# Decoder trunk on 8 cores: all 22 feed-forward product chunks held before the down projection, its output in the recurrence's scratch; rotary tables per tile; first layer's transfers reordered

### What is the reference?

```python
def rms_norm(x, g):
    xf = x.astype(jnp.float32)
    y = xf * lax.rsqrt(jnp.mean(xf * xf, axis=-1, keepdims=True) + EPS)
    return (y * g.astype(jnp.float32)).astype(x.dtype)
...
def decoder_stack(x, pos, k_bufs, v_bufs, h0s, conv0s,
                  pre_mix_norm, w_in, sinks, conv_w, conv_b, w_a, b_a, w_i, b_i, lam,
                  attn_out_norm, lru_out_norm, w_out, post_mix_norm,
                  pre_ffn_norm, w_gate, w_up, w_down, post_ffn_norm):
    ...
    for l in range(DEPTH):                                   # DEPTH = 4
        hn = rms_norm(x, pre_mix_norm[l])                    # D_MODEL = 1024
        z = hn @ w_in[l]                                     # 512 q, 128 k, 128 v, 512 xb, 512 gate
        q, k, v, xb, gate = jnp.split(z, splits, axis=-1)
        q = rope(q.reshape(B, L, N_Q_HEADS, HEAD_DIM), pos)
        k = rope(k.reshape(B, L, N_KV_HEADS, HEAD_DIM), pos)
        ...
        (windowed attention: 128 keys back, or the cache for the sample rows -> o_att)
        h_seq, hT, nconv = rg_lru(xb, conv0s[l], h0s[l], conv_w[l], conv_b[l],
                                  w_a[l], b_a[l], w_i[l], b_i[l], lam[l])
        o_lru = h_seq * jax.nn.gelu(gate, approximate=True)
        merged = jnp.concatenate([rms_norm(o_att, attn_out_norm[l]),
                                  rms_norm(o_lru, lru_out_norm[l])], axis=-1)
        x = x + rms_norm(merged @ w_out[l], post_mix_norm[l])
        hf = rms_norm(x, pre_ffn_norm[l])
        f = (jax.nn.silu(hf @ w_gate[l]) * (hf @ w_up[l])) @ w_down[l]   # D_FF = 2816
        x = x + rms_norm(f, post_ffn_norm[l])
```

### What does the change do?

- The feed-forward makes all 22 chunks of products first (`H` grows from 11 to 22 chunks) and then runs the down projection: for each output chunk both halves of the weights are summed in one PSUM bank over 22 matmuls. One ScalarE copy moves the result; VectorE's addition is gone.
- `F2` has no storage of its own and is a view of `arena`. ScalarE's copy therefore waits until the recurrence of the next slot is done (its `hg` event).
- The rotary tables have two buffers, one for even and one for odd tiles, and are loaded once per tile, not once per slot.
- First layer: the columns of tile 1 are loaded after the last gate matmul of the first slot; the first `wf` loads wait for the same event; the first four `wm` loads wait for columns of tile 0.
- The copies of the old cache (`sk_old`, `sv_old`, HBM to HBM) are issued at the end of tile 0's attention and not with the recurrence's small loads.

```diff
--- before.py
+++ after.py
@@ -196,7 +196,7 @@
         self.rss = {"m": 0, "l": 0}
         self.rs_of, self.rs_end = {}, {}
         self.norm_of, self.k_of, self.unit_last = {}, {}, {}
-        self.prev_m, self.prev_f = {}, {}
+        self.prev_m, self.prev_f, self.next_m = {}, {}, {}
         self.ao_block, self.block_n = {}, 0
         self.o_end = {}
         self.att_last, self.batch_of, self.on_of = {}, {}, {}
@@ -421,28 +421,29 @@
         self.add("M", "nrs", lo=0, hi=width(t), u=u, **sums, **kw)
 
     def ffn(self, t, l):
-        for hf in range(2):
-            for c in range(11):
-                wg = self.weight("wf", "g", l, 11 * hf + c)
-                tbs = {}
-                for si, (lo, hi) in enumerate(subs_of(t)):
-                    tbs[si] = self.fbs
-                    self.fbs += 1
-                for si, (lo, hi) in enumerate(subs_of(t)):
-                    b = self.hold("f", ("sg", (tbs[si],)))
-                    self.last_group["wf"][wg] = ("g", t, l, hf, c, si)
-                    self.add("F", "g", t=t, l=l, si=si, lo=lo, hi=hi, c=c, hf=hf, w0=wg, tb=tbs[si], bank=b)
-                wu = self.weight("wf", "u", l, 11 * hf + c)
-                for si, (lo, hi) in enumerate(subs_of(t)):
-                    b = self.hold("f", ("h", (t, l, hf, c, si)))
-                    self.last_group["wf"][wu] = ("u", t, l, hf, c, si)
-                    self.add("F", "u", t=t, l=l, si=si, lo=lo, hi=hi, c=c, hf=hf, w0=wu, tb=tbs[si], bank=b)
-            for m in range(8):
+        subs = list(enumerate(subs_of(t)))
+        for c in range(NFF):
+            wg = self.weight("wf", "g", l, c)
+            tbs = {}
+            for si, _ in subs:
+                tbs[si] = self.fbs
+                self.fbs += 1
+            for si, (lo, hi) in subs:
+                b = self.hold("f", ("sg", (tbs[si],)))
+                self.last_group["wf"][wg] = ("g", t, l, c, si)
+                self.add("F", "g", t=t, l=l, si=si, lo=lo, hi=hi, c=c, w0=wg, tb=tbs[si], bank=b)
+            wu = self.weight("wf", "u", l, c)
+            for si, (lo, hi) in subs:
+                b = self.hold("f", ("h", (t, l, c, si)))
+                self.last_group["wf"][wu] = ("u", t, l, c, si)
+                self.add("F", "u", t=t, l=l, si=si, lo=lo, hi=hi, c=c, w0=wu, tb=tbs[si], bank=b)
+        for m in range(8):
+            banks = {si: self.hold("f", ("fa", (t, l, m, si))) for si, _ in subs}
+            for hf in range(2):
                 w = self.weight("wf", "d", l, hf, m)
-                for si, (lo, hi) in enumerate(subs_of(t)):
-                    b = self.hold("f", ("fa" if hf == 0 else "fb", (t, l, m, si)))
+                for si, (lo, hi) in subs:
                     self.last_group["wf"][w] = ("d", t, l, hf, m, si)
-                    self.add("F", "down", t=t, l=l, si=si, lo=lo, hi=hi, c=m, hf=hf, w0=w, bank=b)
+                    self.add("F", "down", t=t, l=l, si=si, lo=lo, hi=hi, c=m, hf=hf, w0=w, bank=banks[si])
 
     def after_ffn(self, t, l):
 
@@ -453,11 +454,12 @@
         slots = [(2 * s + tt, l) for s in range(2) for l in range(DEPTH) for tt in range(2)]
         self.add("M", "setup")
         self.add("M", "x_in", t=0)
-        self.add("M", "x_in", t=1)
         before = None
         for t, l in slots:
             self.prev_m[t, l] = before
             self.prev_f[t, l] = before
+            if before is not None:
+                self.next_m[before] = (t, l)
             if l > 0:
                 self.after_ffn(t, l - 1)
             elif t >= 2:
@@ -469,6 +471,8 @@
             if t % 2 == 0:
                 self.add("WM", "wl_in", t=t, l=l)
             self.head(t, l)
+            if (t, l) == (0, 0):
+                self.add("M", "x_in", t=1)
             self.lru(t, l)
             self.attention(t, l)
             self.out(t, l)
@@ -596,9 +600,9 @@
 ACT_SIGS = ["cexp", "c8", "esink", "sq", "sq0", "nln", "rstd", "xb", "gate", "cv0", "uc", "th", "ax", "rt", "pexp", "v32",
             "fa", "asq", "aln", "ars", "at", "ft"]
 DVE_SIGS = ["prm", "c8b", "act", "ta", "res", "cv", "a2", "iu", "bt", "h0f", "scan", "hl", "hg", "v", "pm", "dd", "rd", "ao",
-            "sg", "h", "fb", "on", "sh", "rc", "rs", "kv", "qk"]
+            "sg", "h", "on", "sh", "rc", "rs", "kv", "qk"]
 POOL_SIGS = ["init", "vo", "pad", "carry", "zs"]
-DMA_SIGS = ["d_prm", "d_msk", "d_idn", "d_rope", "d_gain", "d_wl", "d_xs", "d_h0", "d_kc", "d_vc", "d_sko",
+DMA_SIGS = ["d_prm", "d_msk", "d_idn", "d_rope0", "d_rope1", "d_gain", "d_wl", "d_xs", "d_h0", "d_kc", "d_vc", "d_sko",
             "d_svo", "d_vout", "d_kout", "d_cs", "d_hs", "d_hp", "d_cp", "d_ys"]
 DMA_SIGS += ["d_%s%d_%d" % (n, i, c) for n in ("x", "y") for i in range(2) for c in range(8)]
 DMA_SIGS += ["d_wm%d" % i for i in range(NWM)] + ["d_wf%d" % i for i in range(NWF)]
@@ -654,13 +658,12 @@
         x = sb("x", [128, 8, 1104])
         act = sb("act", [128, 8, 1104], BF16)
         F1 = sb("F1", [128, 8, 600])
-        F2 = sb("F2", [128, 8, TW])
-        H = sb("H", [128, 11, TW], BF16)
+        H = sb("H", [128, NFF, TW], BF16)
         QKt = sb("QKt", [128, 5, TW], BF16)
         vsb = sb("vsb", [128, 6, 2, VP], BF16)
         wsl = {"wm": [sb("wm%d" % i, [128, 8 * 128], BF16) for i in range(NWM)],
                "wf": [sb("wf%d" % i, [128, 11 * 128], BF16) for i in range(NWF)]}
-        rope = sb("rope_sb", [128, 2, TW])
+        ropes = [sb("rope0", [128, 2, TW]), sb("rope1", [128, 2, 512])]
         prm = sb("prm_sb", [128, DEPTH, 80])
         c8 = sb("c8", [128, DEPTH, 24])
         q25 = sb("q25", [128, 1])
@@ -691,6 +694,7 @@
         ssq = sb("ssq", [128, 8])
         ar = sb("ar", [128, 8])
         arena = sb("arena", [128, 8 * TW])
+        F2 = arena[:, :].rearrange("p (c n) -> p c n", c=8)
         xs = sb("xs", [128, 4, NSEQ, 7])
         h0s = sb("h0s", [128, 4, NSEQ])
         hl = [sb("hl%d" % c, [128, 1]) for c in range(4)]
@@ -908,13 +912,15 @@
                         ins = mm(P[s.bank.bank][:, 0:n], w[:, kc, :], act[:, kc, XC(s)], kc == 0, kc == 7)
                     ins.then_inc(S["mm"].h, S["mm"].tick("out", t, l, s.c, si))
                 elif s.kind in ("g", "u"):
-                    dense(s, weight("wf", s.w0, 8), ("pre2", t, l), s.kind, t, l, s.hf, s.c, si)
+                    dense(s, weight("wf", s.w0, 8), ("pre2", t, l), s.kind, t, l, s.c, si)
                 elif s.kind == "down":
                     w = weight("wf", s.w0, 11)
-                    bank_free(s.bank)
+                    if s.hf == 0:
+                        bank_free(s.bank)
                     for kc in range(11):
-                        q.wait_ge(S["h"], S["h"].at(t, l, s.hf, kc, si))
-                        ins = mm(P[s.bank.bank][:, 0:n], w[:, kc, :], H[:, kc, s.lo:s.hi], kc == 0, kc == 10)
+                        hc = 11 * s.hf + kc
+                        q.wait_ge(S["h"], S["h"].at(t, l, hc, si))
+                        ins = mm(P[s.bank.bank][:, 0:n], w[:, kc, :], H[:, hc, s.lo:s.hi], hc == 0, hc == NFF - 1)
                     ins.then_inc(S["mm"].h, S["mm"].tick("d", t, l, s.hf, s.c, si))
 
         def act_program(steps):
@@ -951,7 +957,7 @@
                         src = x[:, c, XC(s)]
                     elif s.what == "post2":
                         for sj in range(len(subs_of(t))):
-                            q.wait_ge(S["fb"], S["fb"].at(t, l, c, sj))
+                            q.wait_ge(S["fa"], S["fa"].at(t, l, c, sj))
                         src = F2[:, c, lo:hi]
                     else:
                         q.wait_ge(S["lg"], S["lg"].at(plan.k_of[t, l, 3], 1))
@@ -1093,15 +1099,14 @@
                     else:
                         ins.then_inc(S["sq0"].h, S["sq0"].tick(s.u))
                 elif s.kind == "g":
-                    q.wait_ge(S["mm"], S["mm"].at("g", t, l, s.hf, c, si))
+                    q.wait_ge(S["mm"], S["mm"].at("g", t, l, c, si))
                     if s.tb >= 2:
                         q.wait_ge(S["h"], S["h"].at("f", s.tb - 2))
                     fn(tmpf[s.tb % 2][:, 0:n], P[s.bank.bank][:, 0:n], AF.Tanh, scale=0.5).then_inc(S["ft"].h, S["ft"].tick(s.tb))
-                elif s.kind == "down" and s.hf == 0:
-                    q.wait_ge(S["mm"], S["mm"].at("d", t, l, 0, c, si))
-                    before = plan.prev_f[t, l]
-                    if before is not None:
-                        q.wait_ge(S["res"], S["res"].at(plan.norm_of["post2", *before], 7))
+                elif s.kind == "down" and s.hf == 1:
+                    q.wait_ge(S["mm"], S["mm"].at("d", t, l, 1, c, si))
+                    beside = plan.next_m.get((t, l), (t, l))
+                    q.wait_ge(S["hg"], S["hg"].at(plan.k_of[beside[0], beside[1], 3]))
                     copy(F2[:, c, lo:hi], P[s.bank.bank][:, 0:n]).then_inc(S["fa"].h, S["fa"].tick(t, l, c, si))
 
         def pt_free(q, k):
@@ -1231,7 +1236,8 @@
```

(34 more changed lines are left out.)

### What does the profiler show before the change?

How to read it: one execution, slowest core, us unless ns; L and a number is a source line. 1 busy time by engine, 2 the same in 40 slices (tenths; PEclk the granted TensorE clock), 3 DMA queues, 4 the chain that set the end, 5 groups by cost and what they waited for, 6 DMA issues and landing times.

```text
span 3239.6 us, 58274 instructions; the slowest of 8 cores (3215.9 to 3239.6 us)
## 1 busy us (share of the span) xinstructions
PE 2916.0 (90%) x17597; PEld 1390.3 (43%) x17928; DVE 2020.7 (62%) x3788; ACT 1728.7 (53%) x2991; POOL 741.8 (23%) x1443
## 2 busy tenths in 40 slices
PE   3579998899999999999988879999999999999997
PEld 1334444344444444444444334444444444444443
DVE  2665585575675846758546546676757576757553
ACT  2556345465464654656526536474756566565721
POOL 1112222122221222212222222222222222222221
PEclk8689998999999999999999989999999999999999
DMA  9568888687887878877798698788998889989797
GB/s 159 73 82 126 117 130 124 99 131 116 132 121 132 132 110 137 129 108 124 107 167 140 102 170 130 122 137 134 139 143 143 132 137 146 147 129 137 114 165 132
DMA packets 270875, 417.77 MB, mean 129 GB/s; under 512 B 84656, under 2 KB 88752, under 8 KB 270512
## 3 DMA queue, kind: packets, MB, share of 16 engines
q0 software_dynamic: 208928, 375.67, 76.4%
q1 hardware_dynamic: 61648, 38.35, 5.4%
HBM read 779.52 MB, written 18.12 MB: 246 GB/s over the span
## 4 chain that ended last, share of the span: by engine, by line
PE 63%; DVE 13%; issue 9%; ACT 7%; DMA 6%; SPq 1%; DVEq 0%; another core or an unknown queue 0%; ACTq 0%; POOL 0%; POOLq 0%
PE P L763 63%; ACT L926 2%; DMA wm<-w_out_u 2%; DVE tmpf L1121 2%; DVE act L1121 2%; ACT rstd_m L926 2%; DVE F L1121 2%; DVE arena L1121 1%; DMA x<-xT_in 1%; DVE arena L1216 1%; DMA wm<-w_in_u 1%; DMA xs<-stc 1%; DMA yT<-x 1%; DVE tmpa L1117 1%; DVE tmpa L1238 1%
## 5 line engine op out<-in xcount | busy, mean ns | idle before, releaser
L763 PE MATMUL P<-act,wf 128*128 128x512 bf16 (+1 forms) x6908 | 1351.1, 346 | 90.9 <-DVE tmpf L1121 68.2
L763 PEld LDWEIGHTS P<-act,wf 128*128 128x128 bf16 x7040 | 592.5, 99 | 750.3 <-issue 147.8
L763 PE MATMUL P<-act,wm 128*128 128x512 bf16 (+1 forms) x3285 | 644.5, 348 | 47.2 <-DMA wm<-w_out_u 21.2
L763 PE MATMUL P<-H,wf 128*128 128x512 bf16 (+1 forms) x3452 | 662.9, 343 | 6.2 <-DMA wf<-w_down_u 1.4
L1121 DVE SCALAR_TENSOR_TENSOR tmpf<-tmpf,P 128x512 f32<-128x512 f32 (+1 forms) x440 | 259.7, 591 | 353.8 <-ACT tmpf L926 353.3
L763 PEld LDWEIGHTS P<-act,wm 128*128 128x128 bf16 x3360 | 289.8, 100 | 372.8 <-issue 74.3
L763 PEld LDWEIGHTS P<-H,wf 128*128 128x128 bf16 x3520 | 294.7, 98 | 320.2 <-issue 11.1
L926 ACT ACTIVATE tmpf<-P 128x512 f32<-128x512 f32 (+1 forms) x440 | 228.6, 524 | 315.5 <-PE P L763 299.5
L930 ACT COPY F<-P 128x512 f32<-128x512 f32 (+2 forms) x400 | 204.1, 512 | 310.2 <-PE P L763 303.0
L1343 POOL DMA_DIRECT2D wf<-w_up_u x352 | 186.3, 529 | 702.8 <-PE P L763 681.5
L926 ACT ACT_TABLE_LOAD x248 | 318.2, 1283 | 52.3 <-PE P L763 37.0
(11 more groups left out here) (108 smaller groups left out, 2400.6 us busy)
## 6 DMA issues: line engine op xcount, KB each, us to landing
wf<-w_gate_u POOLq DMA_DIRECT2D x352, 256.0 KB, 4.9
wf<-w_up_u POOLq DMA_DIRECT2D x352, 256.0 KB, 4.9
wf<-w_down_u POOLq DMA_DIRECT2D x256, 352.0 KB, 6.6
wm<-w_in_u POOLq DMA_DIRECT2D x224, 256.0 KB, 5.5
wm<-w_out_u POOLq DMA_DIRECT2D x128, 256.0 KB, 5.5
yT<-x SPq DMA_DIRECT2D x32, 256.0 KB, 7.9
x<-xT_in SPq DMA_DIRECT2D x24, 256.0 KB, 19.4
rope_sb<-rope SPq DMA_DIRECT2D x12, 512.0 KB, 8.2
```

The costliest lines, as they stand in the source:

```text
L763: return nc.tensor.matmul(out, lhsT=lhsT, rhs=rhs, start=start, stop=stop)
```

### How long did it take before?

| | |
|---|---|
| time, median of 3 runs | 3274.32 us (3242.04 to 3654.43) |
| time of the profiled execution | 3240.6 us |
| its span (slowest core) | 3239.6 us; all cores 3215.9 to 3239.6 us |
| TensorE (PE) busy | 2916.0 us, 90% |
| VectorE (DVE) busy | 2020.7 us, 62% |
| ScalarE (ACT) busy | 1728.7 us, 53% |
| GpSimd (POOL) busy | 741.8 us, 23% |
| mean granted TensorE clock | 0.963 |
| all packets moved by DMA | 417.77 MB, mean 129 GB/s |

### What happened to the run time?

Run time went up by 1.2%.

| | before | after |
|---|---|---|
| median | 3258.18 us (4 runs, the three of above among them) | 3308.49 us (3284.96 to 3689.17, 4 runs) |
| ratio to before | 1 | 1.0125, 95% interval 1.0074 to 1.0176 |
| span of the profiled execution, median of the 8 cores | 3228.5 us | 3268.1 us |
| VectorE busy, profiled core | 2020.7 us | 1925.7 us |

The medians also hold executions in which one die ran at a lower clock; the ratios leave such executions out. The change made the kernel slower, clear of noise, by about 40 us (1.0125 of 3240), and the median lies above the predicted range of 3180 to 3270 us.

What follows compares the result with a forecast made beforehand. The prediction took TensorE to bound the kernel: 3274 us minus 20 for the start, minus 15 for VectorE, and about 15 less for the median standing above an undisturbed run, gave 3224 us, with 3180 to 3270 us in 8 cases of 10.

Steps and rivals of the forecast that it cites:

- VectorE loses 94.4 us of additions and 15 to 20 us of that come back.: Steady part: with 94.4 us of VectorE additions gone, TensorE waits less for feed-forward banks and squares, perhaps 15 to 20 us gained.
- The recurrence beside gate and up chunks alone "costs some of this".: Steady part: the recurrence beside gate and up chunks alone, VectorE already 0.9 busy, costs an unsized part of VectorE's gain.
- The output projection gets the light down projection beside it.: Steady part: the output projection was to run beside the light down projection; no size of its own was given.
- The copy's new wait on the recurrence does not bind.: Around 2100 us: the recurrence ended at 2160 us, the down projection would begin near 2190 us, so the wait should not bind.
- The strongest case for slower in the prediction: Crowded by gate and up work, the recurrence ends late; down copies wait, TensorE loses 5 to 8 us in 15 slots: about 3300 us.
- The start gains 18 to 25 us.: First 80 us: with other transfers put off, small convolution state and rotary table come some 20 us earlier, gaining 18 to 25 us.
- The median before stands above the profiled execution, so take 15 us off.: Whole kernel: the profiled execution at 3240.6 us shows the median above an undisturbed run, so about 15 us less.

### Why was the prediction wrong: the price of the down projection's new place was set too low?

**The main cause.** The kernel took 1.0125 of the time before (1.0074 to 1.0176) because the feed-forward now makes all 22 product chunks ahead of the down projection. In the order before, half of the down projection ran beside the next slot's recurrence: TensorE was fed for 20 us there by matmuls that ask ScalarE and VectorE for nothing until 11 of them are summed. Now that stretch is filled with gate and up chunks, each of which needs a tanh on ScalarE and two operations on VectorE before its PSUM banks are free. Two kernels with equal ScalarE and VectorE operations, one with two halves (it leaves the first half's down output out of the result) and one with all 22 held, both with the old order of transfers, took 0.9946 (0.9927 to 0.9965) and 1.0200 (1.0167 to 1.0233) of the kernel before: the order costs 2.5%, about 82 us by these ratios and 66 us in the profiled executions. With VectorE's gate step left out of both they took 0.9748 and 0.9782, and with tanh, gate step and all but 8 columns of the product left out 0.9609 and 0.9616. From the end of tile 2's first slot to the end of its last one ("tiles 2 and 3" in what follows, six slots) the order cost 31, 23 and 5 us in these three pairs. The loss goes away with the vector work, so it is neither the matmuls' order by itself nor the weights' arrival. What of it is ScalarE's and what VectorE's was not separated: the gate step alone took 8 of the 31 us away there, tanh and product together the next 18.

**How the crowded stretch costs 24 us in tiles 2 and 3 (31 us at equal work).** Between the two kernels with equal work, from the first projection of the mixer to the end of its recurrence, VectorE went from 0.76 to 0.85 busy, ScalarE from 0.63 to 0.70 and TensorE from 0.973 to 0.937. (In the kernel before, VectorE was 0.75 and ScalarE 0.70 busy there.) The timeline of the changed kernel has the pattern in each of these six slots (start, us, instruction, idle before it); first TensorE,

```profile
2342.67 2.75 PE L767 MATMUL P<-act,wf 128*128 128x512 bf16 x12
...
2347.79 0.38 PE L767 MATMUL P<-sql,ones 128*128 128x512 bf16 x1 [1.94 <-ACT sql L932]
2349.73 0.59 PE L767 MATMUL P<-act,wf 128*128 128x512 bf16 x1 [1.56 <-DVE tmpf L1126]
```

and then what ScalarE and VectorE did meanwhile:

```profile
2344.75 1.28 ACT L932 ACT_TABLE_LOAD   x1
...
2346.04 1.08 ACT L932 ACTIVATE tmpf<-P 128x512 f32<-128x512 f32 x2
2346.80 1.28 DVE L1221 TENSOR_TENSOR_SCAN arena<-arena,hl 128x512 f32<-128x512 f32 x1 [0.17 <-DVE arena L1122]
2347.01 0.63 ACT L932 ACTIVATE sql<-F 128x512 bf16<-128x512 f32 x1
2347.66 1.28 ACT L932 ACT_TABLE_LOAD   x1
...
2348.90 0.68 DVE L1126 SCALAR_TENSOR_TENSOR tmpf<-tmpf,P 128x512 f32<-128x512 f32 x1
```

TensorE's last gate or up group ended at 2345.42 us and filled the third of its three feed-forward banks. ScalarE, behind a table load, begins the two tanh at 2346.04 us and does them ahead of the square that TensorE's norm sum waits for. VectorE goes through scan, copy and the recurrence's product (1.28, 0.15 and 0.69 us) before it comes to the gate step, although both tanh were done 1.8 us earlier. The gate step ends at 2349.58 us and TensorE goes on at 2349.73, so an earlier square would only have made the second gap longer: part of the time that is put down to `sql` belongs to the full banks. Within the second of these gaps of 1.94 and 1.56 us, at 2348.8 us, the granted clock of TensorE fell to its lower level (1.2 instead of 2.4 GHz) for 6.8 us, which costs up to 3.4 us more; on most cores it fell for 3.4 us around the same pair of gaps, which costs half as much. From the end of tile 1's last slot on, the waits on `sql` rose from 3.2 to 14.4 us, mean of the cores (1.9 to 14.4 us in the pair with equal work), and the clock's share in tiles 2 and 3 from 1.7 to 11.9 us, median of the cores. The Trainium skill, "Perfetto Trace Analysis", section "Optimizing Tensor Performance", wants independent matmul groups to rotate through different banks so that ScalarE's and VectorE's evacuation overlaps the next group's matmuls. The trace agrees as far as the banks reach: with three banks in turn TensorE ran on until 2345.42 us, and then stood with all three full.

**Step by step.**

- *VectorE loses 94.4 us of additions and 15 to 20 us of that come back.* Right as far as it was measured alone: two halves with no addition (and with no copy of the first half's output) took 0.9946 of the time, 17 us (11 to 24 by the interval).
- *The recurrence beside gate and up chunks alone "costs some of this".* This is the step that failed. The place was seen, and VectorE at 0.9 busy was named (over the whole stretch it was 0.75 before and 0.85 after); the price was set below the gain of 15 to 20 us, so that 15 us of gain stayed in the sum, and it was 82 us (66 in the profiled executions). It was weighed against the work removed, while the work removed (the second half's additions) had not stood in the crowded stretch at all: in the order before, the additions fell between the output projection and the next slot's gate, where VectorE was 0.66 busy with them and 0.55 without. What counts is which stretch gets lighter and which gets heavier, and the crowded one got 8 more units of gate and up (a unit is the weights of one output chunk) in place of 8 of the down projection.
- *The output projection gets the light down projection beside it.* For the greater part it didn't: 14.0 of the 16 down units came behind it, ahead of the next slot's first gate matmul, where VectorE fell to 0.42 busy. A light stretch was made lighter.
- *The copy's new wait on the recurrence does not bind.* Right: 1.9 us of TensorE in the changed kernel, and with the sum kept in other storage and the wait gone the kernel took 1.0140 (1.0112 to 1.0167), no less than with it (1.0125, 1.0074 to 1.0176). The strongest case for slower in the prediction named this wait and gave 3300 us for it; the time was near by luck, as the mechanism was not this one. The recurrence did not even end later: its stretch was 62 us long instead of 67. TensorE paid, not the recurrence.
- *The start gains 18 to 25 us.* About right for the first slot and wrong for the whole. The first slot ended 17 us earlier in the changed kernel, and VectorE's wait for the small convolution state fell from 22.6 to 2.0 us. But with the transfers alone reordered the whole kernel took 0.9982 of the time (0.9962 to 1.0003), about 6 us less: its first slot ended 19 us earlier, and most of that was lost in the slots behind. There TensorE waited 31.2 us for the output projection's weights from 430 to 1040 us, against 14.3 us before. In the changed kernel the traces show the old cache's copies issued at 536.5 and 538.1 us, just ahead of those weights:

```profile
536.54 1.48 SPq L1441 DMA_DIRECT2D sk_old<-cache_kT  x1
538.07 3.97 SPq L1441 DMA_DIRECT2D sv_old<-cache_vj  x1
```

and between 540 and 580 us the weights took (KB each, us to landing)

```profile
wf<-w_down_u POOLq DMA_DIRECT2D x3, 352.0 KB, 28.5
wm<-w_out_u POOLq DMA_DIRECT2D x4, 256.0 KB, 25.2
sv_old<-cache_vj SPq DMA_DIRECT2D x1, 992.0 KB, 34.0
```

  where the whole span's median for `w_out_u` is 5.4 us; TensorE stood still for 20.7 us. Before, the copies were issued at 551.9 us and the wait there was 9.6 us. With the transfers alone reordered, the copies went out at 504 us and TensorE still waited 16.8 us for the same weights, with the small loads of the convolution state and of `h0s` on their way from 517 to 575 us. So what took the gain back, the copies' place or those loads, stays open: a kernel with the copies put back and the rest of the start kept was not run.
- *The median before stands above the profiled execution, so take 15 us off.* The median after stands above its profiled execution as well (3308.49 against 3284.96 us); nothing was to be taken off.

**The sum as it came out,** in ratios: the addition gone 0.9946; the order, with the rotary tables and the scratch in it, 1.0255; together 1.0200. The start then brings 1.0200 to 1.0125, about 24 us by the ratios, with intervals that allow anything from near zero to 50 us; in the profiled executions it is 22 us in the first slot (407.0 us with the old start, 385.0 with the new one) less 4 us in the rest of the first pair (1448.4 and 1452.5 us) and 4 us in tile 2's first slot (218.3 and 221.9 us). The rotary tables per tile were not run alone; in the pair with nearly no vector work they differ too, and that pair differs by 0.07% in all.

### What carries over to other kernels?

Where a dependent chain (here a recurrence) shares engines with filler work, price the filler by what it asks of the chain's engines in that stretch and not by its total. Put filler that asks little (long PSUM sums) beside the chain, and filler with evictions where VectorE and ScalarE are free; here half of the down projection beside the recurrence was 2.5% faster than none, and more than half was not run. Work removed from an engine is priced in the stretch where it stood: here 95 us less of VectorE in a stretch that was 0.66 busy did not make up for a rise from 0.76 to 0.85 in another. To tell order from load, run pairs with equal work on every engine, then take the suspected load out of both: here 2.5%, 0.3%, 0.1%. And compare them by stretches as well, as the 0.3% was 23 us of loss in one stretch and 20 us of gain in another.

### What did the runs show of the hardware that was not expected?

Gaps of 1.5 to 3 us cost more than their length. In the changed kernel TensorE's granted clock fell to its lower level around two gaps of 1.94 and 1.56 us, for 3.4 us on most cores and for 6.8 us on the profiled one, and around one gap of 2.84 us for 3.4 us. In tiles 2 and 3, behind tile 2's first slot, the clock took 11.9 us, where it took 1.7 before, beside 17 us of added gaps. In the kernel before, the five last slots of that stretch had no gap above 1.4 us on any core and lost nothing to the clock. A load of the 96 KB convolution state took 28.9 us to land in the changed kernel in the middle of the run, nearly as long as the 992 KB cache copies that were issued as it ended (32.8 and 34.0 us). It is made of small packets: with the transfers alone reordered, SyncE's queue moved 0.10 MB in 6013 packets in 40 us while it and the state `h0s` were on their way.
